# Norm gains loaded as single rows and spread by a product with ones, and cache rows read four in a run to a partition

**Profile.** How to read it: one execution, slowest core, us unless ns; L and a number is a source line. 1 busy time by engine, 2 the same in 40 slices (tenths; PEclk the granted TensorE clock), 3 DMA queues, 4 the chain that set the end, 5 groups by cost and what they waited for, 6 DMA issues and landing times.

```text
span 2387.1 us, 35351 instructions; the slowest of 8 cores (2368.6 to 2387.1 us)
## 1 busy us (share of the span) xinstructions
PE 2093.6 (88%) x10865; PEld 974.0 (41%) x10865; DVE 993.0 (42%) x1469; ACT 1075.2 (45%) x1608; POOL 529.9 (22%) x846
## 2 busy tenths in 40 slices
PE   5665748866999999999999999999899999999698
PEld 1222422432454444444444444444444444444343
DVE  2424346353546445444544444434533353322332
ACT  2322324333443543464456535664477645765210
POOL 3420160250116013401430134011600133000101
PEclk8776868987999999999999999999999999999799
DMA  6788685599665655565556555656554644443854
GB/s 195 250 272 264 215 283 179 184 280 256 205 214 166 172 155 198 175 171 183 167 177 169 181 165 175 158 152 193 180 150 133 198 162 129 124 144 138 272 177 130
DMA packets 274327, 446.89 MB, mean 187 GB/s; under 512 B 53365, under 2 KB 188698, under 8 KB 269793
## 3 DMA queue, kind: packets, MB, share of 16 engines
q1 hardware_dynamic: 274146, 444.63, 60.7%
HBM read 372.83 MB, written 66.40 MB: 184 GB/s over the span
## 4 chain that ended last, share of the span: by engine, by line
PE 73%; DMA 7%; issue 6%; SPq 4%; ACT 3%; DVE 3%; POOL 3%; DVEq 0%; ACTq 0%; POOLq 0%
PE ps L1224 21%; PE ps L1237 12%; PE ps L1432 10%; PE ps L1421 9%; SPq L632 4%; PE ps L1150 3%; PE ps L1466 2%; PE ps L1283 2%; DMA FR<-w_ffn_in 2%; PE ps L1470 2%; PE ps L1273 2%; PE ps L1320 2%; DMA VT<-s_v 1%; PE ps L1327 1%; POOL SM L988 1%
## 5 line engine op out<-in xcount | busy, mean ns | idle before, releaser
L1695 ACT ACTIVATE RS<-ps 128x1024 bf16<-128x1024 f32 (+2 forms) x600 | 571.6, 956 | 429.1 <-PE ps L1421 420.5
L1224 PE MATMUL ps<-H,FR 128*128 128x512 bf16 x2816 | 690.3, 385 | 12.3 <-DVE TG L1856 11.2
L1224 PEld LDWEIGHTS ps<-H,FR 128*128 128x128 bf16 x2816 | 272.4, 99 | 328.4 <-issue 37.7
L1432 PE MATMUL ps<-RS,VT 128*128 128x512 bf16 (+4 forms) x1288 | 336.4, 350 | 29.2 <-ACT RS L1710 27.8
L1237 PE MATMUL ps<-FR,AT 128*128 128x512 bf16 x1408 | 348.2, 379 | 2.0 <-DMA FR<-s_ffn_out 2.0
L1967 DVE RECIPROCAL RS<-RS 64x256 f32<-64x256 f32 (+1 forms) x144 | 220.5, 1566 | 247.6 <-ACT RS L1710 247.1
L1421 PE MATMUL ps<-QT,KR 96*128 96x512 bf16 (+1 forms) x1024 | 277.6, 363 | 46.5 <-DMA VT<-s_v 25.9
L986 POOL TENSOR_SCALAR SM<-SM 128x1 f32<-128x1 f32 (+3 forms) x132 | 34.3, 260 | 903.0 <-ACT XN L1532 661.2
L1045 POOL TENSOR_TENSOR XB<-TH,XB 128x512 f32<-128x512 f32 (+1 forms) x66 | 83.6, 1267 | 611.3 <-DVE TH L1869 611.3
L1237 PEld LDWEIGHTS ps<-FR,AT 128*128 128x128 bf16 x1408 | 135.3, 97 | 164.2 <-issue 6.7
L1856 DVE SCALAR_TENSOR_TENSOR TG<-TH,ps 128x512 f32<-128x512 f32 (+1 forms) x198 | 124.8, 630 | 185.3 <-ACT TH L1583 183.7
(11 more groups left out here) (179 smaller groups left out, 2088.4 us busy)
## 6 DMA issues: line engine op xcount, KB each, us to landing
FR<-s_ffn_in SPq DMA_DIRECT2D x176, 512.0 KB, 5.0
FR<-s_ffn_out SPq DMA_DIRECT2D x396, 128.0 KB, 3.4
VT<-s_v SPq DMA_DIRECT2D x112, 256.0 KB, 4.7
SF<-w_ada SPq DMA_DIRECT2D x24, 1024.0 KB, 9.8
FR<-w_ffn_in SPq DMA_DIRECT2D x44, 512.0 KB, 7.1
KR<-s_k SPq DMA_DIRECT2D x112, 192.0 KB, 3.8
XE<-x_p SPq DMA_DIRECT2D x32, 512.0 KB, 5.5
XB<-x_p SPq DMA_DIRECT2D x32, 512.0 KB, 5.3
```

What stands on the lines that cost most here:

```text
L1224: ins = e.matmul(PS[F.bank(b)](0, 128, 0, (1, fb.NQ)), lhsT=FR(0, 128, u * 512 + kc * 256 + part * 128, (1, 128)), rhs=h2_of(fb, kc), star ...
L1432: ins = e.matmul(PS[4](0, 128, c0, (1, NQ - c0)), lhsT=VT(0, rk, vo, (1, 128)), rhs=RSb(0, rk, pb + col + c0, (1, NQ - c0)), start=(w == 0 ...
L1695: e.activation(out=RSb(0, rk, pb + off, *dims), in_=PS[2 * (u % 2)](0, rk, off, *dims), func=AF.Exp, scale=SCALE).then_inc(S["a_exp"], 1)
```

**Old kernel.**

| | us |
|---|---|
| time, median of 3 runs | 2391.99 |
| lowest and highest of them | 2390.2, 2483.54 |
| the profiled execution's time | 2388.68 |
| its span (slowest core) | 2387.1 |
| spans of its cores | 2368.6 to 2387.1 |
| TensorE busy | 2093.6 |
| ScalarE busy | 1075.2 |
| VectorE busy | 993.0 |
| GpSimd busy | 529.9 |

**Reference program.**

```python
def rmsnorm(x, g):
    y = x * lax.rsqrt(jnp.mean(x * x, axis=-1, keepdims=True) + EPS)
    return y * g

def mla_queries(c_q, pos, q_norm_g, w_uq, qn_g, qr_g):
    q = (rmsnorm(c_q, q_norm_g) @ w_uq).reshape(B, T, N_HEADS, QK_HEAD)
    q_nope = rmsnorm(q[..., :QK_NOPE], qn_g)               # gain of 64
    q_rope = rope(rmsnorm(q[..., QK_NOPE:], qr_g), pos)    # gain of 32
...
    ckv = rmsnorm(c_kv, w['kv_norm_g'])                    # gain of 256
    krope = rope(rmsnorm(k_r, w['kr_g']), pos)             # gain of 32
...
        # decode: 2048 past frames, (2048, 256) and (2048, 32) float32 on each core
        ckv_all = jnp.concatenate([past[0], ckv], axis=1)
        krope_all = jnp.concatenate([past[1], krope], axis=1)
        k, vv = mla_keys_values(ckv_all, krope_all, w['w_ukv'], w['kn_g'])   # gain of 64
        y_b = attend(q, k, vv, pos, k_pos)                 # every past frame is visible
```

**Change tried.** The nine loads that repeated a gain vector for each of the 128 partitions become nine loads of a single row each, into 512 neighbouring columns of partition 0 (`R_ROW`), issued before the other constants. TensorE multiplies a row of ones (row 0 of `C_SEL`) by that row, which puts it on all partitions of a PSUM bank, and VectorE copies it to the old places in two pieces. TensorE does this ahead of its first cache work, VectorE ahead of its first weight conversion. The cache loads give each partition four neighbouring rows instead of rows 128 apart, so a partition's data is one run of 4 KB (and one of 512 B for the rotary part) instead of four of 1 KB (four of 128 B).

```diff
@@ -242,6 +242,7 @@
 
 R_SQ, R_QR, R_T1, R_T2, R_CT, R_KR, R_K1, R_K2, R_CKV = 0, 1280, 1536, 1792, 2048, 2368, 2400, 2432, 2464
 R_P, R_OSB, R_R = 0, 2048, 3072
+R_ROW = 2688
 N_QF, N_KF, N_CQ, N_J = 0, 768, 1536, 2816
 S_TAB, S_KRO, S_ST = 0, 512, 640
 ST_A, ST_C, ST_CR, ST_X, ST_N, ST_NR = 0, 28, 52, 76, 78, 82
@@ -342,7 +343,7 @@
 
 
 SEMS = """
-ldc ld_vec g_const g_tab g_mask mask st_v a_silu v_c p_ws
+ldc ld_row p_row v_row ld_vec g_const g_tab g_mask mask st_v a_silu v_c p_ws
 bgl0 bgl1 bgl2 v_bg bst0 bst1 bst2 bst3 p_ada v_ms ld_bada p_md v_md v_cA a_gbc
 ldc_c0 ldc_c1 g_ccb p_cT v_cT p_ckv a_cv v_cred_X g_crs v_ckn g_ckr p_ckT a_ckT st_c0 st_c1
 ld_e a_esq g_eps g_ers v_exn a_nsq g_nrs v_nxn p_nT a_h2 v_h2 a_hT
@@ -473,7 +474,7 @@
     def id_(n):
         return CB(0, n, B_ID, (1, n))
 
-    N_LDC = 11
+    N_LDC = 2
 
     st = ExitStack()
     S = {name: st.enter_context(nc.semaphore(name)) for name in SEMS}
@@ -631,16 +632,20 @@
             else:
                 e.dma_start(out=out, in_=in_).then_inc(sem, 16)
 
+        def gains():
+
+            c = S["ld_row"]
+            ld(RS(0, 1, R_ROW, (1, 64)), qn_g.d(0, (64, 1), (1, 64)), c)
+            ld(RS(0, 1, R_ROW + 64, (1, 32)), qr_g.d(0, (32, 1), (1, 32)), c)
+            ld(RS(0, 1, R_ROW + 96, (1, 32)), kr_g.d(0, (32, 1), (1, 32)), c)
+            ld(RS(0, 1, R_ROW + 128, (1, 256)), kvg.d(0, (256, 1), (1, 256)), c)
+            ld(RS(0, 1, R_ROW + 384, (1, 64)), kn_g.d(0, (64, 1), (1, 64)), c)
+            for hf in range(2):
+                ld(RS(0, 1, R_ROW + 448 + hf * 16, (1, 16)), qr_g.d((1 - hf) * 16, (16, 1), (1, 16)), c)
+                ld(RS(0, 1, R_ROW + 480 + hf * 16, (1, 16)), kr_g.d((1 - hf) * 16, (16, 1), (1, 16)), c)
+
         def consts():
             c = S["ldc"]
-            ld(CF(0, 128, C_GQ, (1, 64)), qn_g.d(0, (0, 128), (1, 64)), c)
-            ld(CF(0, 128, C_KNG, (1, 64)), kn_g.d(0, (0, 128), (1, 64)), c)
-            ld(CF(0, 128, C_QRG, (1, 32)), qr_g.d(0, (0, 128), (1, 32)), c)
-            ld(CF(0, 128, C_KRG, (1, 32)), kr_g.d(0, (0, 128), (1, 32)), c)
-            ld(CF(0, 128, C_KVG, (1, 256)), kvg.d(0, (0, 128), (1, 256)), c)
-            for hf in range(2):
-                ld(CF(0, 128, C_QRS + hf * 16, (1, 16)), qr_g.d((1 - hf) * 16, (0, 128), (1, 16)), c)
-                ld(CF(0, 128, C_KRS + hf * 16, (1, 16)), kr_g.d((1 - hf) * 16, (0, 128), (1, 16)), c)
             ld(RS(0, 128, 0, (128, 4), (1, 128)), w_s.d(0, (128, 128), (128 * 128, 4), (1, 128)), c)
             ld(RS(0, 1, 1024, (1, 512)), b_s.d(0, (512, 1), (1, 512)), c)
 
@@ -700,9 +705,10 @@
                 q.wait_ge(BST[b], BGP[l][3][b])
 
         def load_cache(g):
+
             o = 1152 * (g % 2)
-            ld(XB(0, 128, o, (288, 4), (1, 256)), cckv.d(g * 512 * 256, (256, 128), (128 * 256, 4), (1, 256)), S["ldc_c%d" % (g % 2)])
-            ld(XB(0, 128, o + 256, (288, 4), (1, 32)), ckr.d(g * 512 * 32, (32, 128), (128 * 32, 4), (1, 32)), S["ldc_c%d" % (g % 2)])
+            ld(XB(0, 128, o, (1, 1024)), cckv.d(g * 512 * 256, (1024, 128), (1, 1024)), S["ldc_c%d" % (g % 2)])
+            ld(XB(0, 128, o + 1024, (1, 128)), ckr.d(g * 512 * 32, (128, 128), (1, 128)), S["ldc_c%d" % (g % 2)])
 
         def main_load(n, name):
             i, _ = MP[(n, name)]
@@ -844,6 +850,7 @@
         bg_load(1)
         load_cache(0)
         bg_load(2)
+        gains()
         bias_load(0)
         consts()
         load_cache(1)
@@ -1000,12 +1007,12 @@
                 g = i // 4
                 q.wait_ge(S["ldc_c%d" % (g % 2)], 32 * (g // 2 + 1))
                 q.wait_ge(S["p_cT"], i - 1)
-                e.tensor_copy(out=XBb(0, 128, 4608 + 256 * (i % 2), (1, 256)), in_=XB(0, 128, 1152 * (g % 2) + 288 * (i % 4), (1, 256))).then_inc(S["g_ccb"], 1)
+                e.tensor_copy(out=XBb(0, 128, 4608 + 256 * (i % 2), (1, 256)), in_=XB(0, 128, 1152 * (g % 2) + 256 * (i % 4), (1, 256))).then_inc(S["g_ccb"], 1)
             if 0 <= i - 2 < 16:
                 j = i - 2
                 q.wait_ge(S["p_ckT"], j - 1)
                 e.tensor_copy(out=XBb(0, 128, 7680 + 768 * (j % 2) + 64, (96, 8), (1, 32)),
-                              in_=XB(0, 128, 1152 * (j // 4 % 2) + 288 * (j % 4) + 256, (0, 8), (1, 32))).then_inc(S["g_ckr"], 1)
+                              in_=XB(0, 128, 1152 * (j // 4 % 2) + 1024 + 32 * (j % 4), (0, 8), (1, 32))).then_inc(S["g_ckr"], 1)
             if 0 <= i - 1 < 16:
                 j = i - 1
                 q.wait_ge(S["v_cred_X"], j + 1)
@@ -1049,7 +1056,7 @@
                     fills(s)
                 continue
             q.wait_ge(S["ld_tab"], 16 * (n + 1))
-            q.wait_ge(S["ldc"], 16 * N_LDC)
+            q.wait_ge(S["v_row"], 1)
             for k, (o, gC, gS) in enumerate(((0, C_QRG, C_QRS), (64, C_KRG, C_KRS))):
                 for part, g_ in ((0, gC), (1, gS)):
                     ins = e.tensor_tensor(out=SM(0, B.rows, S_TAB + o + part * 32, (128, B.NT), (1, 32)),
@@ -1113,6 +1120,8 @@
         q.wait_ge(S["ld_vec"], 80)
         q.wait_ge(S["g_const"], 11)
         e.matmul(PS[7](0, 128, 0, (1, 37)), lhsT=RS(0, 37, 1536, (1, 128)), rhs=IDF(0, 37, 0, (1, 37)), start=True, stop=True).then_inc(S["p_ws"], 1)
+        q.wait_ge(S["ld_row"], 144)
+        e.matmul(PS[0](0, 128, 0, (1, 512)), lhsT=CF(0, 1, C_SEL, (1, 128)), rhs=RS(0, 1, R_ROW, (1, 512)), start=True, stop=True).then_inc(S["p_row"], 1)
         q.wait_ge(S["a_silu"], 1)
 
         def part_end(part):
@@ -1724,8 +1734,13 @@
         e.tensor_copy(out=CF(0, 128, C_SC, (1, 2), (2, 8)), in_=PS[7](0, 128, 21, (8, 2), (1, 8))).then_inc(S["v_c"], 1)
         q.wait_ge(S["v_c"], 1)
 
+        q.wait_ge(S["p_row"], 1)
+        e.tensor_copy(out=CF(0, 128, C_GQ, (1, 448)), in_=PS[0](0, 128, 0, (1, 448)))
+        e.tensor_copy(out=CF(0, 128, C_QRS, (1, 64)), in_=PS[0](0, 128, 448, (1, 64))).then_inc(S["v_row"], 1)
+
         def small_weights():
             q.wait_ge(S["ldc"], 16 * N_LDC)
+            q.wait_ge(S["v_row"], 1)
             e.tensor_copy(out=RSb(0, 128, 1024, (1, 512)), in_=RS(0, 128, 0, (1, 512))).then_inc(S["v_c"], 1)
             e.tensor_tensor(out=CF(0, 128, C_GQ, (1, 64)), in0=CF(0, 128, C_GQ, (1, 64)), in1=CF(0, 128, C_KNG, (1, 64)), op=ALU.mult).then_inc(S["v_c"], 1)
             q.wait_ge(S["g_const"], 11)
```

**Estimate beforehand.** The prediction took the opening to be bound by waits through the SyncE queue, and later slices by TensorE. A `w_ada` load leaving 8 us earlier, most of it reaching the end, gave 2385 us, range 2376 to 2394 us.

**Outcome.** Slower: a run takes 0.7% more time than it did.

The kernel became slower. The changed kernel took 2407.31 us in the median of 7 runs (lowest 2397.14), the kernel before 2391.99 us; the ratio is 1.007, with a 95% interval from 1.005 to 1.009. The profiled execution of the changed kernel took 2403.53 us, with spans of 2378.0 to 2402.0 us on its cores, against 2368.6 to 2387.1 us before.

What follows compares the result with a forecast made beforehand.

Steps and rivals of the forecast that it cites:

- when the rows land and when the `w_ada` load leaves: In the opening: gain rows land behind the weight loads at about 20 us; the `w_ada` load leaves at about 25.5 us.
- 8 us earlier: SyncE queue in the opening: the `w_ada` load, issued at 33.37 us before, leaves at about 25.5 us.
- 3 to 5 us later, which its wait before 42 us hides: Opening, TensorE: first transposes start 3 to 5 us later, covered by its existing wait for the `w_ada` load.
- most of the 8 us should reach the end: After the opening: TensorE sets the pace, so most of 8 us is kept, less a little at 122 to 240 us.
- The other side: Opening: rows land at 28 us, holding TensorE and conversion until 33 us or later; full DMA takes the rest; about 2395 us.

**Why the prediction was wrong.**

**The main cause.** The change makes TensorE and VectorE wait for the nine row loads before they do anything else in the opening. These loads are short to issue but land behind megabytes of weights, so everything of the opening starts late. In the changed kernel TensorE is released at 20.88 us, by the last row, does the product until 22.9 us, and starts its first `w_ukv` product at 25.9 us in the median core, 6.5 us later than before. With the product and the copies moved to step 2 of the opening, its third, and the loads in the same order, the kernel is at 1.0005 of the time before, against 1.007. With the wait alone put back there it is at 1.0037, about half of the loss; the rest goes with the product and the copies at the head. The kernel before with such a wait added is at 1.0029 (1.0003 to 1.0056). The new cache layout alone is at 0.9998.

The last row was issued at 10.22 us and landed at 20.74 us. The 1 MB load of `w_ada` issued ahead of the rows, at 6.02 us, landed at 21.24 us. The DMA engines were 0.97 busy from 8.9 to 19.7 us (the last three numbers are the granted clock, the DMA share and GB/s):

```profile
8.90:19.70 10.80, 0.00 (x0) 0.00 (x0) 0.00 (x0) 2.19 (x4) 2.03 (x4) 1.00 0.97 280
```

By the Trainium skill, "DMA: Bandwidth & Descriptors", section "Queues, rings and completion order", each DMA engine consumes its descriptors in ring order. The trace agrees: the last row, of 64 bytes, landed 10.5 us after its issue and within 0.5 us of the 1 MB load ahead of it.

**Right: when the rows land and when the `w_ada` load leaves.** The prediction put the landing at about 20 us and the issue of the third `w_ada` load, on which TensorE was seen to wait, at about 25.5 us; measured were 20.7 us (slowest core) and 26.1 us (median). Luck has a part in the second: the product took 2.04 us where 1.4 were forecast and the conversion 1.67 instead of 2.46, and the two misses cancel. The prediction calls this load the fourth `w_ada` load; it is the fourth background load and the third of `w_ada`.

**Wrong: the load leaves "8 us earlier".** This took the slowest core as the kernel. On it the load left at 33.37 us, but the median core of the same execution sent it at 26.9 us and four cores before 26 us. The third `w_ada` piece was multiplied at 33.7 to 44.4 us before and at 39.5 to 41.4 us after: three cores of before, among them the one of the page, lay where all lie now or later, the others were ahead of it, and the median lost 2.9 us. Stalls of a queue that differ from core to core have to be read on several cores.

On the slowest core, too, the load was not what TensorE waited for most. These are its rows before the change:

```profile
35.99 0.43 DVE L1729 CAST RS<-RS 128x512 bf16<-128x512 f32 x1 [7.42 <-DMA RS<-b_s]
37.59 1.06 PE L1163 MATMUL ps<-CB,XB 128*96 128x128 bf16 x8 [6.76 <-DVE XB L1834]
42.34 5.64 PE L1150 MATMUL ps<-SF,CF 128*2 128x512 f32 x8 [1.56 <-DMA SF<-w_ada]
```

VectorE stood 7.42 us for the small constants, of which `b_s` is the last, and TensorE 6.76 us for VectorE; the `w_ada` load cost it 1.56 us. The prediction has no term for that wait.

**Wrong: TensorE starts "3 to 5 us later, which its wait before 42 us hides".** This step is where the forecast gain is lost. The first `w_ukv` product came 6.5 us later in the median, the first transposes 5.7 us, and the wait that was to hide it hardly exists outside the slow cores: cores 0, 2 and 5 have none over 1.5 us. This is TensorE on core 0 of the kernel before, from its timeline:

```profile
18.45 1.86 PE L1172 MATMUL ps<-H,XB 128*128 128x512 bf16 x4 [0.54 <-DVE XB L1834]
20.25 5.25 PE L1150 MATMUL ps<-SF,CF 128*2 128x512 f32 x8
...
33.72 3.59 PE L1150 MATMUL ps<-SF,CF 128*2 128x512 f32 x8 [0.38 <-DMA SF<-w_ada]
```

It waits 0.38 us for the third `w_ada` piece. From the first `w_ukv` product to that piece there are 14 to 15 us of work (40.4 less 25.9 in the changed kernel's medians), so a first product at 25.9 us means a third `w_ada` product at 40.4 us, however early the weights land.

**Wrong: "most of the 8 us should reach the end".** Neither a gain nor a loss passed through the next stretch unchanged. With the product moved to step 2 the opening ended 3.8 us earlier than before in the median core, and at the 16th `VT<-s_v` load (229.0 us before the change) 0.4 us were left. In the changed kernel it ended 2.1 us later, and that load went 8.8 us later; the end was 16.2 us later in this pair of executions, and 11 us in the middle of all that count. The slowest core shows it most. Its last `w_ukv` product came at 116.8 us after the change (core 7) and at 123.0 before (core 3), 6.2 us earlier; core 7 by itself gained 3.6 us. The 16th `VT<-s_v` load of the slowest core still went 3.1 us later (239.7 and 236.6 us), so its whole loss arises behind the opening.

Part of the growth can be seen on core 0. Both kernels, timeline of TensorE, the same `w_ada` product between the same neighbours; first before, then changed:

```profile
122.87 1.87 PE L1273 MATMUL ps<-HT,MR 128*128 128x64 bf16 x32 [3.18 <-ACT HT L1559]
...
132.43 3.60 PE L1150 MATMUL ps<-SF,CF 128*2 128x512 f32 x8
135.96 0.30 PE L1373 MATMUL ps<-SO,XE 128*64 128x256 bf16 x1
```

```profile
128.39 1.87 PE L1283 MATMUL ps<-HT,MR 128*128 128x64 bf16 x32 [3.17 <-ACT HT L1569]
...
141.60 6.49 PE L1159 MATMUL ps<-SF,CF 128*2 128x512 f32 x8 [2.52 <-DMA SF<-w_ada]
148.02 0.30 PE L1383 MATMUL ps<-SO,XE 128*64 128x256 bf16 x1
```

At the first line the changed kernel is 5.5 us late. It then waits 2.52 us for its weights, and the product takes 6.49 us instead of 3.60; at the last line it is 12.1 us late. The busy time by stretch on core 0 (us; busy PE, PEld, DVE, ACT, POOL with their counts; granted clock; DMA share; GB/s), before and then changed, shows at which clock the same product took longer:

```profile
132.40:136.00 3.60, 3.60 (x13) 0.64 (x10) 0.87 (x3) 0.00 (x0) 1.57 (x6) 1.00 1.03 377
```

```profile
141.60:148.10 6.50, 6.50 (x9) 0.93 (x10) 0.00 (x0) 0.00 (x0) 0.00 (x0) 0.55 1.07 310
```

The granted clock was 1.00, the level of 2.4 GHz, in the first and 0.55, nearly all at 1.2 GHz, in the second; TensorE had just stood idle for the load. With the product moved to step 2 the same core came to this place early and lost its lead there:

```profile
119.47 1.87 PE L1284 MATMUL ps<-HT,MR 128*128 128x64 bf16 x32 [3.16 <-ACT HT L1570]
...
129.87 5.20 PE L1157 MATMUL ps<-SF,CF 128*2 128x512 f32 x8 [0.64 <-DMA SF<-w_ada]
134.99 0.30 PE L1384 MATMUL ps<-SO,XE 128*64 128x256 bf16 x1
```

It is 3.4 us ahead of the kernel before at the first line and 1.0 us at the last. So a late kernel met a long wait and a low clock here, and an early one a short wait and a product of 5.20 us. This is one core and one place; it is not shown that such waits account for the whole growth, nor that lateness alone brings them on.

One rival to the growth stays open. After the change the cores end the opening close together (the last `w_ukv` product within 2.8 us of each other, 10.5 before), and may then get in each other's way. With the product moved they were within 4.5 us, without a loss, but also 3.8 us early, and that lead was gone 120 us later. With the wait put back the opening ended as before (116.1 and 116.0 us), and the kernel was at 1.0037. No run separates the closer alignment from the lateness. That the wait, the product and the copies at the head make the loss is shown; how it grows behind the opening is not.

**The other side.** The prediction named the mechanism, the rows holding TensorE and the conversion, but asked for a landing at 28 us. A landing at 20.7 us, close to the forecast, was enough.

**What to carry to other kernels.**

Here a small load was about as late as the large ones queued ahead of it, so where it was consumed mattered more than what it cost to issue: put the wait for such a load at its first real use, or where the engine would wait anyway, and not at the head of an in-order program. When a saving is read from the page of the slowest core, look at the same instruction on the other cores first; the median core may not have the wait. And a lead or a delay at the entry of a stretch limited by DMA is no forecast of the end: here a lead of 3.8 us was given back and a delay of 2.1 us grew.

**What the runs showed of the hardware.**

The kernel before, in one execution, issued one and the same load at 24.8 us on one core and at 35.1 us on another. With single rows for the spread gain loads, and nothing held at the head, the 8 cores lay within 3.0 us (14.05 to 17.04 us); in the changed kernel, where that load waits for the conversion behind the rows, within 0.9 us. A spread gain load took SyncE 0.35 to 2.4 us to issue in the kernel before, a single row 0.25 to 0.62 us in the changed one.

TensorE's first products after its long idle at the head took nearly twice as long as the same ones later: 1.86 us for the four of a cache tile, then 1.02 us, and 2.04 us for the product with ones at 20.88 us against 1.12 us when it is done in step 2 of the opening. By the durations the engine was at its 1.2 GHz level there. The granted clock reads 1.00 for this stretch, but the first level that the trace of this core holds begins at 28.9 us, so that is no reading. The Trainium skill, "TensorE: Matmul & The Clock Gate", section "What's actually happening", has it that the throttled level is the default and activity releases it; the durations agree with that.
